# Rounding the weights of a core's own projections in half units instead of whole ones

## The chip, the cores and the metric

The kernel runs on one Trainium2 chip, as one program on all eight of its cores. The cores exchange nothing; each computes two of the sixteen 128-token blocks of the output and, for them, all keys and values that they need. The time is the device time of the slowest core, in microseconds (us). Engine names are those of the profile: PE is the matrix engine (PEld its weight loads), DVE the vector engine, ACT the scalar engine, POOL GpSimd, SP the queue that issues the DMAs.

## The reference, cut to what matters

One decoder layer on 2048 tokens of width 1024, in float32:

```python
h = rms_norm(x, g_norm) * (1.0 + scale) + shift      # scale, shift, gate from c @ w_ada
proj = h @ w_in                                      # one projection, cut by columns into
qa, ka, va, za, qb, kb, vb, fb, zb, ga, gb = split_cols(proj, IN_SPLITS)
att_a = sliding_window_gqa_sinks(rope(qa), rope(ka), va, sinks)     # 8 window heads
cum   = cumsum(log_sigmoid(fb + b_f))                               # forget gate
att_b = forgetting_attention(qb, kb, vb, cum)                       # 8 heads over all tokens
y_a, y_b = (att_a * silu(za)) @ w_o_swa, (att_b * silu(zb)) @ w_o_fox
x = x + gate * ((sigmoid(ga) * y_a + sigmoid(gb) * y_b) @ w_out)
return rms_norm(x, g_final)
```

The matrix engine reads operands rounded to a shorter float (fp32r), so each float32 product is computed as three: each operand is written as hi + lo, and hi·hi + hi·lo + lo·hi are accumulated. The hi part is the value rounded as it is copied, the lo part the difference.

## The kernel before, in words

Each core works in two stages. In the first, up to about 249 us of the profiled execution, it computes keys and values of all tokens. In the second it computes its own projections (queries, gate paths and merge gates of its two blocks), then eight window heads, eight forgetting heads, and the output products.

The weights of the second stage come in **units** of 128 rows by 1024 columns (512 KB), numbered `u`. A unit holds two groups of 128 rows of a 512-column tile of `w_in`, so its columns 0 to 511 (half 0) and 512 to 1023 (half 1) enter different products. Units 18 to 49 (`U_TILE` to `U_OA - 1`) are the 32 units of the eight own projection tiles, four units to a tile. Each passes through these steps, on five engines:

- SP loads it into one of three `raw` buffers (`load_unit`), once the unit three before has been read by everyone.
- ACT rounds it into `wd_hi`, one of two buffers (`hi_unit`, line 1246, waits by `wait_unit_free` for all products of the unit two before).
- DVE subtracts to get the lo part of half 0 into `wd_lo`, POOL that of half 1 (`lo_unit`, line 591). Both wait for `unit_hi`.
- PE multiplies: per half six matmuls of 512 columns (lines 906 to 908: hi·hi, hi·lo, lo·hi, for each of two blocks), through `own_products`. Half 0 waits for DVE's part and half 1 for POOL's. After half 1 it increments `unit_done`.

`second_stage()` writes one order of steps by hand, and each engine walks through this same list, doing what in a step is its own. A tile's list is a `piece` (one half's products) per step, after every second piece a `split` of the unit two further on, and small steps of other work between: `log_forget` 0, 1 and 2 (the log of the forget gate: an exponential and a logarithm on ACT, each with a table load, and a chain of small DVE operations, lines 1655 to 1669), `forget_sums` and `forget_cum` (the cumulative sum on PE), `rope_k` (keys turned by position, DVE lines 1705 to 1710), `forget_lo` (DVE line 1674, which gives `c_lo`; the first transposes `turn_k`, PE line 1084, wait for it), `rope_q` and transposes of queries. Nothing overtakes on an engine: DVE reaches the lo part of unit 22 only after the chain of `log_forget` 2, which its list has ahead of it. The split of unit 20 stands behind `log_forget` 0, that of unit 21 behind `log_forget` 1, that of unit 22 behind `log_forget` 2. The tiles 0 to 3 are computed so; the pieces of tiles 4 to 7 are spread between the steps of the window heads.

Of the kernel before, what the change touches and what calls it, by code (L numbers as in the profile page):

```python
# [21 lines left out]
ACT = mybir.ActivationFunctionType  # L22
# [17 lines left out]
CH = 512  # L40
# [26 lines left out]
U_TILE = 18  # L67
U_OA = U_TILE + 4 * len(TILES)
# [7 lines left out]
WD = 2  # L76
# [188 lines left out]
def build(nc, I, out):  # L265
# [19 lines left out]
    maxima = [x for x in order if x[0] == "score" and (HEADS[x[1]][0] == SWA or x[2] in (1, 5))]  # L285
    no_m = {(x[1], x[2] // 5): n for n, x in enumerate(maxima)}
    split_units = [u for u in range(UNITS) if u not in WG]
    split_no = {u: n for n, u in enumerate(split_units)}

    LATE_WV = WV[2:]  # L290
    raw_units = [u for u in range(UNITS) if u not in LATE_WV and u not in OWN_RAW]
# [19 lines left out]
    def sem(name):  # L311
        return stack.enter_context(nc.semaphore(name))

    with ExitStack() as stack:
# [117 lines left out]
        out_unit_loaded = [sem(f"out_unit_loaded{i}") for i in range(len(OWN_RAW))]  # L432
        late_loaded = [sem(f"late_value_unit_loaded{i}") for i in range(2)]
        unit_hi = sem("unit_hi")
        unit_lo = sem("unit_lo_by_pool")
        unit_lo_v = sem("unit_lo_by_vector")
        gate_used = sem("gate_unit_used")
# [112 lines left out]
        def wd_of(part, u):  # L550

            n = u - U_LATE
            if n >= 0 and n % 4 < 2:
                k = 4 * (n % 4) + 2 * part
                return h_own[:, k:k + 2, :].rearrange("p k c -> p (k c)")
            return (wd_hi if part == 0 else wd_lo)[:, wd_no[u] % WD, :]

        def raw_of(u):
            if u in OWN_RAW:

                k = u - U_OUT
                if k < 2:
                    return res[:, k, :]
                return p[:, 1, (k - 2) * D:(k - 1) * D] if k < 5 else p[:, 0, 2 * D:3 * D]
            if u in LATE_WV:
                return ada_w[:, 2 + u - LATE_WV[0]].rearrange("p a k -> p (a k)")[:, 0:2 * VF]
            return raw[:, raw_no[u] % RAW, 0:(2 * VF if u in WV else 2 * CH)]
# [18 lines left out]
        def lo_unit(eng, engine, done, u, half=None):  # L586

            hi, lo = unit_parts(u)
            cols = slice(0, hi.shape[-1]) if half is None else slice(half * CH, (half + 1) * CH)
            eng.wait_ge(unit_hi, split_no[u] + 1)  # L590
            engine.tensor_tensor(lo[:, cols], raw_of(u)[:, cols], f32(hi[:, cols]), ALU.subtract).then_inc(done, 1)  # L591

        def wait_unit_free(eng, u):

            n = wd_no.get(u, 0)
            if U_LATE <= u < U_LATE + 2:

                eng.wait_ge(used_p, len(value_no))
            elif u >= U_LATE:
                eng.wait_ge(unit_done, products_of(u - 4))  # L600
            elif WD <= n < 2 * WD:

                eng.wait_ge(a_done, 4)
            elif n >= WD:
                eng.wait_ge(unit_done, products_of(u - WD))

        def products_of(u):

            return wd_no[u] - len(WA) + 1

        def wait_raw(eng, u):
            if u in LATE_WV:
                eng.wait_ge(late_loaded[u - LATE_WV[0]], 16)
            elif u in OWN_RAW:
                eng.wait_ge(out_unit_loaded[u - U_OUT], 16)
            else:
                eng.wait_ge(raw_loaded[raw_no[u] % RAW], 16 * (raw_no[u] // RAW + 1))
# [13 lines left out]
        with nc.Block() as block:  # L631
# [271 lines left out]
            def _(pe):  # L903
# [153 lines left out]
                for at, (step, *what) in enumerate(order):  # L1057
                    key = (step, *what)
                    if step == "piece":
                        d, uu, kk = what  # L1060
                        u, k = U_TILE + 4 * d + uu, 2 * uu + kk
                        if k == 0:
# [3 lines left out]
                            elif d:  # L1066
# [2 lines left out]
                        last = own_products(u, lambda b: tile_bank[d] + b,  # L1069
                                            lambda b: (h_own[:, k, b * P:(b + 1) * P], h_own[:, k, PT_ + b * P:PT_ + (b + 1) * P]),  # L1070
                                            kk, k == 0, k == KT - 1)
                        if kk:
                            last.then_inc(unit_done, 1)
                    elif step == "forget_sums":
                        forget_sums()
                    elif step == "forget_cum":
# [165 lines left out]
            def _(act):  # L1242
                def hi_unit(u):
                    wait_raw(act, u)
                    wait_unit_free(act, u)
                    nc.scalar.activation(unit_parts(u)[0], raw_of(u), ACT.Copy).then_inc(unit_hi, 1)  # L1246

# [664 lines left out]
```

## Time and profile before

| | us |
|---|---|
| time before, median of 3 runs | 504.19 (503.51 to 522.33) |
| profiled execution | 506.11 |
| span of its slowest core (core 6) | 504.4 |
| spans of the other cores | 497.8 to 503.7 |

| engine, core 6 | busy, us | share of the span |
|---|---|---|
| PE | 453.5 | 90% |
| DVE | 349.1 | 69% |
| ACT | 243.3 | 48% |
| POOL | 169.9 | 34% |

The profile page shows one execution, on its slowest core. Its own time, 506.11 us, is 1.7 us more than the span of that core, and 1.9 us more than the median of the timed runs. A row of a timeline has the start in us, the duration, the engine, the line of the kernel and the operation with its tiles; in square brackets behind it is how long the engine had been idle, and what ended the idle time. A duration of a matmul includes its way through the array, so consecutive ones overlap, and it is the distance between their starts that counts.

### The profile page before, as it was taken

Reading aid. Unit: us, or ns where it says so; the run is one execution under the profiler, and the core shown is the slowest. Engines: PE = TensorE matmul, PEld = TensorE weight load, DVE = VectorE, ACT = ScalarE, POOL = GpSimd, SP = SyncE. Lnnn points to the kernel's source line nnn. Section 1 sums busy time; section 2 is a strip of 40 time slices with the busy share of each in tenths; the row PEclk is TensorE's granted clock in tenths of the full one; section 3 lists DMA queues with packets and bytes.
Section 4 is the critical chain, followed back from the end, with each engine's and each line's share of the span. In section 5 each row is a group of like instructions: output and inputs, shape, how many; then the busy total and the mean of one; then the engine's idle time right before and its main releaser. Section 6 shows DMA issues by size and latency. Waiting matters only on the chain. (4 is left out here: it accounts for less than half of the span.)

```text
span 504.4 us, 7617 instructions; the slowest of 8 cores (497.8 to 504.4 us)
## 1 busy us (share of the span) xinstructions
PE 453.5 (90%) x2654; PEld 386.4 (77%) x2654; DVE 349.1 (69%) x690; ACT 243.3 (48%) x461; POOL 169.9 (34%) x200
## 2 busy tenths in 40 slices
PE   2665989999999999999979999999998999999993
PEld 0543987999898989899957877788866777777782
DVE  1587687647877777684578544656669999847756
ACT  2411644513232425142373466676578876775432
POOL 3000051101111111104044674678734635246550
PEclk9995899999999999999998999999999999999997
DMA  7977827473465655533353454378775657816802
GB/s 229 321 239 258 306 52 212 107 242 95 126 233 142 210 167 170 152 99 92 108 183 125 147 172 150 116 262 288 245 263 179 242 181 252 324 43 211 331 0 83
DMA packets 47903, 92.72 MB, mean 184 GB/s; under 512 B 5157, under 2 KB 32229, under 8 KB 44518
## 3 DMA queue, kind: packets, MB, share of 16 engines
q1 hardware_dynamic: 47866, 92.24, 56.7%
q8 instruction: 21, 0.34, 0.3%
q14 instruction: 16, 0.13, 0.1%
HBM read 72.15 MB, written 20.07 MB: 183 GB/s over the span
## 5 line engine op out<-in xcount | busy, mean ns | idle before, releaser
L591 POOL TENSOR_TENSOR wd_lo<-raw,wd_hi 128x512 fp32r<-128x512 f32 (+1 forms) x40 | 64.8, 1620 | 68.0 <-ACT wd_hi L1246 67.3
L829 POOL TENSOR_TENSOR k_lo<-k_sum,k_hi 128x256 fp32r<-128x256 f32 x32 | 23.4, 741 | 187.4 <-ACT k_hi L1283 168.6
L938 PE MATMUL ps<-h_ring,wk_hi 128*128 128x512 f32 x224 | 79.4, 397 | 2.2 <-DVE k_sum L1522 2.2
L906 PE MATMUL ps<-wv_hi,h_ring 128*128 128x264 f32 (+1 forms) x224 | 63.8, 285 | 0.0
L907 PE MATMUL ps<-wv_lo,h_ring 128*128 128x264 f32 (+1 forms) x224 | 63.2, 282 | 0.0
L908 PE MATMUL ps<-wv_hi,h_ring 128*128 128x264 f32 (+1 forms) x224 | 63.2, 282 | 0.0
L939 PE MATMUL ps<-h_ring,wk_lo 128*128 128x256 f32 x224 | 62.6, 280 | 0.0
L906 PE MATMUL ps<-wd_hi,h_own 128*128 128x512 f32 (+1 forms) x144 | 58.0, 403 | 4.6 <-DVE wd_lo L591 3.1
L591 DVE TENSOR_TENSOR wd_lo<-raw,wd_hi 128x512 fp32r<-128x512 f32 x38 | 31.4, 828 | 42.5 <-ACT wd_hi L1246 42.3
L1246 ACT ACTIVATE wd_hi<-raw 128x1024 fp32r<-128x1024 f32 x40 | 42.0, 1056 | 33.2 <-PE ps L908 30.5
L908 PE MATMUL ps<-wd_hi,h_own 128*128 128x512 f32 (+1 forms) x144 | 55.9, 388 | 0.0
L907 PE MATMUL ps<-wd_lo,h_own 128*128 128x512 f32 (+1 forms) x144 | 55.8, 388 | 0.0
L1283 ACT ACTIVATE k_hi<-k_sum 128x256 fp32r<-128x256 f32 x32 | 13.4, 418 | 78.5 <-DVE k_sum L1522 78.5
L938 PEld LDWEIGHTS ps<-h_ring,wk_hi 128*128 128x128 f32 x224 | 42.0, 187 | 11.8 <-DVE k_sum L1522 2.5
L939 PEld LDWEIGHTS ps<-h_ring,wk_lo 128*128 128x128 f32 x224 | 42.3, 189 | 0.0
L906 PEld LDWEIGHTS ps<-wv_hi,h_ring 128*128 128x128 f32 x224 | 42.2, 188 | 0.0
L907 PEld LDWEIGHTS ps<-wv_lo,h_ring 128*128 128x128 f32 x224 | 42.2, 188 | 0.0
L908 PEld LDWEIGHTS ps<-wv_hi,h_ring 128*128 128x128 f32 x224 | 42.1, 188 | 0.0
L1522 DVE TENSOR_REDUCE k_sum<-ps 128x256 f32<-128x512 f32 x32 | 21.5, 686 | 29.8 <-PE ps L939 29.0
L1747 DVE TENSOR_TENSOR h_own<-ps,h_own 128x512 fp32r<-128x512 f32 x48 | 32.7, 684 | 9.4 <-ACT h_own L1436 9.2
L1160 PE MATMUL ps<-ident,p 128*128 128x128 f32 x224 | 33.9, 273 | 3.7 <-DVE h_own L1747 2.1
L1160 PEld LDWEIGHTS ps<-ident,p 128*128 128x128 f32 x224 | 26.8, 141 | 12.2 <-DVE h_own L1747 4.1
(256 smaller groups left out, 1093.0 us busy)
## 6 DMA issues: line engine op xcount, KB each, us to landing
raw<-in_w_units SPq DMA_DIRECT2D x56, 512.0 KB, 4.8
ada_w<-in_ada_t SPq DMA_DIRECT2D x8, 1025.0 KB, 17.1
xt<-in_x_t SPq DMA_DIRECT2D x8, 1024.0 KB, 8.1
v_parts<-v_st SPq DMA_DIRECT2D x16, 512.0 KB, 3.6
kA<-k_parts SPq DMA_DIRECT2D x8, 1024.0 KB
v<-v_parts SPq DMA_DIRECT2D x8, 1024.0 KB, 6.1
k_parts<-k_hi SPq DMA_DIRECT2D x64, 64.0 KB, 2.3
k_parts<-k_lo SPq DMA_DIRECT2D x64, 64.0 KB, 2.3
```

The costliest lines, as they stand in the source:

```text
L591: engine.tensor_tensor(lo[:, cols], raw_of(u)[:, cols], f32(hi[:, cols]), ALU.subtract).then_inc(done, 1)
L829: gp.tensor_tensor(k_lo[:, idx % K_RING, :], k_sum[:, idx % 2, :], f32(k_hi[:, idx % K_RING, :]), ALU.subtract).then_inc(k_lo_ready, 1)
L906: nc.tensor.matmul(o, hi, w_hi, start=begin, stop=False)
L907: nc.tensor.matmul(o, hi, w_lo, start=False, stop=False)
L908: return nc.tensor.matmul(o, lo, w_hi, start=False, stop=end)
L938: nc.tensor.matmul(o, wk_hi[:, k, cols], h[:, k, :], start=(k == 0), stop=False)
L939: return nc.tensor.matmul(o[:, 0:PT_], wk_lo[:, k, cols], h[:, k, 0:PT_], start=False, stop=(k == KT - 1))
L1160: last = nc.tensor.transpose(ps[:, turn_bank[key], s * P:(s + 1) * P], p[:, i % 2, a:a + P], ident[:])
L1246: nc.scalar.activation(unit_parts(u)[0], raw_of(u), ACT.Copy).then_inc(unit_hi, 1)
L1283: nc.scalar.activation(k_hi[:, idx % K_RING, :], k_sum[:, idx % 2, :], ACT.Copy).then_inc(k_hi_ready, 1)
L1522: nc.vector.tensor_reduce(k_sum[:, idx % 2, :], src, AX.X, ALU.add).then_inc(k_summed, 1)
L1747: nc.vector.tensor_tensor(pt_of(n)[:, :, 1, :], ps[:, turn_bank[key], :].rearrange("p (s t) -> p s t", s=4), f32(pt_of(n)[:, :, 0, :]), AL ...
```

## The change

Each of the 32 units of the own projections is rounded by two instructions of 512 columns instead of one of 1024. A new semaphore `tile_hi` counts halves. The first half waits only until the first half's products of the unit two before are done (a second new semaphore, `first_half_done`, which PE increments after each half 0); the second waits, as the whole did, for all products of that unit. The first two units, 18 and 19, wait as before. The lo parts of DVE and POOL each wait for the rounding of their own half. The other units (key, value, window, output weights) keep the whole rounding and the semaphore `unit_hi`, renumbered.

```diff
     split_units = [u for u in range(UNITS) if u not in WG]
-    split_no = {u: n for n, u in enumerate(split_units)}
+    tile_units = range(U_TILE, U_OA)
+    hi_no = {u: n for n, u in enumerate(u for u in split_units if u not in tile_units)}
...
         unit_hi = sem("unit_hi")
+        tile_hi = sem("tile_unit_half_hi")
+        first_half_done = sem("tile_unit_first_half_products_done")
...
             cols = slice(0, hi.shape[-1]) if half is None else slice(half * CH, (half + 1) * CH)
-            eng.wait_ge(unit_hi, split_no[u] + 1)
+            if u in tile_units:
+                eng.wait_ge(tile_hi, 2 * (u - U_TILE) + half + 1)
+            else:
+                eng.wait_ge(unit_hi, hi_no[u] + 1)
             engine.tensor_tensor(lo[:, cols], raw_of(u)[:, cols], f32(hi[:, cols]), ALU.subtract).then_inc(done, 1)
...
-                        if kk:
-                            last.then_inc(unit_done, 1)
+                        last.then_inc(unit_done if kk else first_half_done, 1)
...
                 def hi_unit(u):
                     wait_raw(act, u)
+                    if u in tile_units:
+                        for half in range(2):
+                            cols = slice(half * CH, (half + 1) * CH)
+                            if half == 0 and u >= U_TILE + WD:
+                                act.wait_ge(first_half_done, products_of(u - WD))
+                            else:
+                                wait_unit_free(act, u)
+                            nc.scalar.activation(wd_of(0, u)[:, cols], raw_of(u)[:, cols], ACT.Copy).then_inc(tile_hi, 1)
+                        return
                     wait_unit_free(act, u)
                     nc.scalar.activation(unit_parts(u)[0], raw_of(u), ACT.Copy).then_inc(unit_hi, 1)
```

Two places of ACT's order show it. The first is the start of the second stage, units 20, 21 and 22 around the logarithm of the forget gate (`soft`; in brackets the semaphores waited for). Before:

```order
L1354 ACTIVATE soft<-soft 128x128 [waits logit_ready]
L1246 ACTIVATE wd_hi<-raw 128x1024 [waits unit_products_done,raw_loaded0]
L1357 ACT_TABLE_LOAD
L1357 ACTIVATE soft<-soft 128x128 [waits one_plus_exp_ready]
L1246 ACTIVATE wd_hi<-raw 128x1024 [waits unit_products_done,raw_loaded1]
L1246 ACTIVATE wd_hi<-raw 128x1024 [waits unit_products_done,raw_loaded2]
```

And with the change:

```order
L1368 ACTIVATE soft<-soft 128x128 [waits logit_ready]
L1257 ACTIVATE wd_hi<-raw 128x512 [waits tile_unit_first_half_products_done,raw_loaded0]
L1257 ACTIVATE wd_hi<-raw 128x512 [waits unit_products_done]
L1371 ACT_TABLE_LOAD
L1371 ACTIVATE soft<-soft 128x128 [waits one_plus_exp_ready]
L1257 ACTIVATE wd_hi<-raw 128x512 [waits tile_unit_first_half_products_done,raw_loaded1]
L1257 ACTIVATE wd_hi<-raw 128x512 [waits unit_products_done]
L1257 ACTIVATE wd_hi<-raw 128x512 [waits tile_unit_first_half_products_done,raw_loaded2]
L1257 ACTIVATE wd_hi<-raw 128x512 [waits unit_products_done]
```

Nothing has changed places; each rounding is two, and only the second of them keeps the old wait. On DVE, at the same place, the order and the operations are the same and only the semaphore of the lo parts is another. Before:

```order
L591 TENSOR_TENSOR wd_lo<-raw,wd_hi 128x512 [waits unit_hi]
L1659 TENSOR_SCALAR soft<-soft 128x128 [waits forget_exp_ready]
L591 TENSOR_TENSOR wd_lo<-raw,wd_hi 128x512 [waits unit_hi]
L1662 TENSOR_SCALAR soft<-soft 128x128 [waits ln_ready]
L1663 TENSOR_SCALAR soft<-soft 128x128 [waits dve_steps]
```

And with the change:

```order
L597 TENSOR_TENSOR wd_lo<-raw,wd_hi 128x512 [waits tile_unit_half_hi]
L1673 TENSOR_SCALAR soft<-soft 128x128 [waits forget_exp_ready]
L597 TENSOR_TENSOR wd_lo<-raw,wd_hi 128x512 [waits tile_unit_half_hi]
L1676 TENSOR_SCALAR soft<-soft 128x128 [waits ln_ready]
L1677 TENSOR_SCALAR soft<-soft 128x128 [waits dve_steps]
```

The lo parts of units 20 and 21 still stand ahead of the operations of the forget gate that follow them.

## Rows read from the trace of the kernel before

**Rows 1.** The page, part 1: busy time of PE and PEld.

```profile
PE 453.5 (90%) x2654; PEld 386.4 (77%) x2654; DVE 349.1 (69%) x690; ACT 243.3 (48%) x461; POOL 169.9 (34%) x200
```

**Rows 2.** Busy time by stretch, core 6: us, engines, clock (PEclk), DMA share, GB/s.

```profile
263.60:276.60 13.00, 12.10 (x43) 9.43 (x43) 10.79 (x22) 4.81 (x9) 6.37 (x6) 0.76 0.34 122
276.60:312.80 36.20, 35.75 (x179) 28.78 (x179) 18.67 (x30) 20.19 (x29) 23.00 (x18) 1.00 0.44 153
313.00:365.90 52.90, 52.34 (x272) 43.46 (x272) 33.87 (x66) 33.85 (x68) 39.50 (x45) 1.00 0.68 225
```

**Rows 3.** Waits, 240 to 372 us: us in total, times, longest.

```profile
ACT wd_hi L1246 <- PE ps L908: 26.4, 19, 2.3
PE ps L906 <- DVE wd_lo L591: 3.1, 2, 2.8
```

**Rows 4.** Timeline of PE, core 6, around its waits.

```profile
257.71 0.50 PE L906 MATMUL ps<-wd_hi,h_own 128*128 128x512 f32 x1 [0.21 <-DVE wd_lo L591]
...
260.38 0.39 PE L908 MATMUL ps<-wd_hi,h_own 128*128 128x512 f32 x1
263.61 0.77 PE L906 MATMUL ps<-wd_hi,h_own 128*128 128x512 f32 x1 [2.85 <-DVE wd_lo L591]
...
276.58 0.63 PE L1084 MATMUL ps<-ident,p 128*128 128x128 f32 x4 [0.89 <-DVE c_lo L1674]
...
296.01 0.50 PE L906 MATMUL ps<-wd_hi,h_own 128*128 128x512 f32 x1 [0.35 <-POOL wd_lo L591]
```

**Rows 5.** Timeline of ACT, core 6: units 20, 21, 22 and 29.

```profile
252.62 1.04 ACT L1246 ACTIVATE wd_hi<-raw 128x1024 fp32r<-128x1024 f32 x1
...
255.67 0.31 ACT L1357 ACTIVATE soft<-soft 128x128 f32<-128x128 f32 x1 [0.71 <-DVE soft L1659]
255.89 1.04 ACT L1246 ACTIVATE wd_hi<-raw 128x1024 fp32r<-128x1024 f32 x1
257.60 1.06 ACT L1246 ACTIVATE wd_hi<-raw 128x1024 fp32r<-128x1024 f32 x1 [0.67 <-PE ps L908]
...
287.57 1.06 ACT L1246 ACTIVATE wd_hi<-raw 128x1024 fp32r<-128x1024 f32 x1 [2.69 <-DMA raw<-in_w_units]
```

**Rows 6.** The page, part 5: ACT's shorter rounding, of 256 columns.

```profile
L1283 ACT ACTIVATE k_hi<-k_sum 128x256 fp32r<-128x256 f32 x32 | 13.4, 418 | 78.5 <-DVE k_sum L1522 78.5
```

**Rows 7.** Timeline of DVE, core 6, 253 to 276 us.

```profile
253.70 0.69 DVE L591 TENSOR_TENSOR wd_lo<-raw,wd_hi 128x512 fp32r<-128x512 f32 x1 [3.29 <-ACT wd_hi L1246]
254.30 1.33 DVE L1659 TENSOR_SCALAR soft<-soft 128x128 f32<-128x128 f32 x1
256.96 0.69 DVE L591 TENSOR_TENSOR wd_lo<-raw,wd_hi 128x512 fp32r<-128x512 f32 x1 [1.33 <-ACT wd_hi L1246]
257.57 1.32 DVE L1662 TENSOR_SCALAR soft<-soft 128x128 f32<-128x128 f32 x1
258.92 1.32 DVE L1663 TENSOR_SCALAR soft<-soft 128x128 f32<-128x128 f32 x1
...
262.78 0.68 DVE L591 TENSOR_TENSOR wd_lo<-raw,wd_hi 128x512 fp32r<-128x512 f32 x1
...
270.76 1.81 DVE L591 TENSOR_TENSOR wd_lo<-raw,wd_hi 128x512 fp32r<-128x512 f32 x1 [1.52 <-ACT wd_hi L1246]
...
274.34 1.69 DVE L591 TENSOR_TENSOR wd_lo<-raw,wd_hi 128x512 fp32r<-128x512 f32 x1
```

**Rows 8.** Timeline of POOL, core 6: lo parts of units 20, 21 and 22, then 30, 31.

```profile
253.74 1.81 POOL L591 TENSOR_TENSOR wd_lo<-raw,wd_hi 128x512 fp32r<-128x512 f32 x1 [14.29 <-ACT wd_hi L1246]
257.07 3.09 POOL L591 TENSOR_TENSOR wd_lo<-raw,wd_hi 128x512 fp32r<-128x512 f32 x2 [1.52 <-ACT wd_hi L1246]
...
294.67 3.04 POOL L591 TENSOR_TENSOR wd_lo<-raw,wd_hi 128x512 fp32r<-128x512 f32 x2
```

**Rows 9.** Timeline of PE, core 7, at the same places as Rows 4.

```profile
259.61 0.47 PE L906 MATMUL ps<-wd_hi,h_own 128*128 128x512 f32 x1 [2.84 <-DVE wd_lo L591]
...
271.07 0.63 PE L1084 MATMUL ps<-ident,p 128*128 128x128 f32 x4 [0.99 <-DVE c_lo L1674]
```

**Rows 10.** Spans and mean granted clock of cores 6 and 7.

```profile
core 6: 504.4 us, clock 0.970
core 7: 498.2 us, clock 0.993
```

## The prediction, made before the changed kernel was run

> **What bounds the kernel now.** I read four views. The page's part 1 first [rows 1]: PE is busy 90% of the span, every other engine 69% or less, so a change pays only by shortening a wait of PE or by raising its clock. Second, the waits [rows 3]. ACT's rounding waits for products 26.4 us in all, 19 times, and this is the wait that the change relaxes. But an engine that waits for PE because it is ahead of PE costs nothing. What counts is PE's own wait for a lo part: 3.1 us in two places, of which one is 2.8 us. Third, the stretches [rows 2]: from 313.0 to 365.9 us, where the units of tiles 4 to 7 are rounded beside the window heads, PE is busy 52.34 of 52.90 us, and from 276.6 to 312.8 it is busy 35.75 of 36.20 us. There is nothing to win there. The one stretch with slack ends at the first transposes of keys, at 276.6 us. Last the timelines of that stretch.
>
> PE shows these waits [rows 4]: 0.21 us at 257.71 (unit 21), 2.85 us at 263.61 (unit 22, for DVE's lo part), 0.89 us at 276.58 (for `c_lo`), 0.35 us at 296.01 (unit 30, for POOL's lo part). Behind the 2.85 us, PE's clock falls: the granted clock is 0.76 from 263.6 to 276.6 us [rows 2], so in 0.48 of the stretch PE ran at 1.2 instead of 2.4 GHz, which costs (1 − 0.76) × 13.0 = 3.1 us.
>
> **Why unit 22 is late.** It is not its rounding: ACT began that at 257.60 and was done by 258.66 [rows 5]. DVE reached the lo part only at 262.78 [rows 7], since its list has the chain of `log_forget` 2 ahead, from 257.57 to 262.78, 5.2 us. The chain follows the lo part of unit 21, that follows the rounding of unit 21 at 255.89, that follows the logarithm at 255.67, which had waited 0.71 us for DVE's L1659, and that stands behind the lo part of unit 20 [rows 5, 7]. So the change acts through this loop.
>
> Three one-instruction steps in it take 1.32 or 1.33 us for 128 columns [rows 7], and each ends as a POOL lo part ends: POOL's first one ends at 253.74 + 1.81 = 255.55 and L1659 at 255.63; its pair of 3.09 us ends at 260.16 and L1663 at 260.24 [rows 7, 8]. A POOL lo part that has begun holds up the DVE operation behind it.
>
> **The change, part by part.**
>
> *Cost of a rounding.* 1024 columns take 1.06 us [rows 5], 256 take 0.418 [rows 6]; on a line between them 512 take 0.63 us. At most a unit costs 2 × 0.63 − 1.06 = 0.20 us more on ACT, 32 units 6.4 us. At least it costs nothing more. Back to back they overlap: the rounding that starts at 255.89 follows a logarithm of 0.31 us that starts at 255.67, 0.09 us before its end. I take 0.20 − 0.09 = 0.11 us a unit, 3.5 us of ACT in all. ACT is busy 20.19 of 36.20 us and 33.85 of 52.90 us in the stretches concerned [rows 2], so this lies beside PE's work; the cover is PE's own products, and if it were gone the price would be the 6.4 us at most.
>
> Here a page speaks against the change. By the Trainium skill (ScalarE: Activation LUTs, section on the ACTIVATE instruction's cost), an instruction of N columns takes 186 ns + 0.833·N ns and neighbours overlap by about 93 ns, so by the page a split costs 93 ns a unit; the sum would carry 3.0 us on ACT instead of 3.5. The trace agrees: 186 + 0.833 × 1024 is 1039 ns, and the rows have 1.04 to 1.06 us.
>
> *PE's added increments and the renamed semaphores.* One increment on a matmul that is there anyway, 32 times: nothing, hidden in the matmul. *Queues:* no DMA, nor SP's order, changes; SP may load a unit's successor as soon as both lo parts are done, which is never later than before.
>
> *Units 20 and 21 (254 to 258 us).* The rounding of unit 20 starts at 252.62 in either case, since ACT is busy until then [rows 5]. Its first half ends at 253.25 instead of 253.66, and DVE's lo part starts at about 253.29 instead of 253.70. Its second half ends at 252.62 + 0.54 + 0.63 = 253.79, so POOL starts about where it did, 253.86. L1659 is ready when DVE's lo part is past its 0.60 us, at 253.89. If POOL's part is first, POOL runs its 1.29 us undisturbed (1.81 in the rows contain a wait of 0.5 for DVE's part), until 255.15; L1659 ends at 255.23, 0.4 us earlier than 255.63. The logarithm and the rounding of unit 21 follow 0.4 us earlier, at 255.49; its first half is done at 256.12, and DVE's lo part starts at 256.16 instead of 256.96, 0.8 us earlier. By the same working POOL's lo part of 21 ends at 258.0, that of 22 at 259.3, the chain's blocked operations end at 259.4 instead of 260.24, and unit 22's lo part starts **0.8 us** earlier. If DVE's operation comes first at each place, only POOL's 2 × 1.29 us from about 256.7 on stay in the chain, and the lo part comes 1.4 us earlier. Less than 0.8 happens only if the first half's rounding took longer than 0.63 us. I take 0.9 us, near the first, since POOL's instruction and DVE's are within 0.03 us of each other and POOL won all three times in the rows. PE's 0.21 us at 257.71 is inside this: PE then waits at unit 22 instead, where the wait stays about 2.4 us.
>
> *Unit 22 to the transposes.* From 263.61 to 276.58 are 12.97 us. PE works 12.97 − 0.89 = 12.1 of them. The end is set by DVE, which gives `c_lo`. In this part DVE's lo part of unit 24 waited 1.52 us for its rounding and then took 1.81 us, and that of unit 25 took 1.69, against 0.69 for one that POOL doesn't hold up [rows 7]. With the change the first half of 24 is rounded after half the products of unit 22, so DVE finds it ready and starts before POOL does. 1.52 + 1.12 + 1.00 = 3.6 us are at stake, and 0.89 are enough: `c_lo` is then there when PE comes. The gain is between 0.0 (if POOL blocks elsewhere in the chain) and **0.89 us**, and I take 0.9, because the margin is four times what is needed. What is late next is PE itself.
>
> *Unit 30.* 0.35 us of wait, 0.5 with what the first matmul after it loses. POOL is late there because unit 29's rounding came at 287.57, 2.69 us held up by its load [rows 4, 5, 8], and that load stands on SP behind the stores of `c_lo`. With `c_lo` earlier it goes: 0.0 to 0.5 us. On other cores there is no such wait, so I take 0.3.
>
> *Sum:* 0.9 + 0.9 + 0.3 = 2.1 us, from bounds of 0.8 and 1.4 + 0.9 + 0.5 = 2.8. Against the profiled execution 506.11 − 2.1 = 504.0; that execution was 1.9 us over the median, and the median is what the forecast is for: 504.19 − 2.1 = **502.1 us**, 0.4% less.
>
> **The rivals.**
>
> 1. *The clock stays up.* The 2.85 us become 2.4 or less, and the fall of the clock doesn't follow. For it: core 7 had 2.84 us of the same wait [rows 9] and needed 11.46 us to the transposes where core 6 needed 12.97; its mean clock is 0.993 against 0.970 [rows 10]. Against it: core 7 shows that the wait's length alone doesn't decide, and 2.4 us is not much less. Without the fall DVE's chain bounds: core 7 waited 0.99 us for `c_lo` still. PE's work there is 12.97 − 0.89 − 3.1 = 9.0 us, so at most 3.1 us more are won, 499.0 us; I take about 2 more, 500.1, as DVE's chain is not that short.
> The Trainium skill (SBUF — State Buffer, on the shared port pair) has it that whichever of a DVE and a GpSimd operation is issued first holds the pair and the other blocks fully. By that rule, if DVE's half came first everywhere, the first term would be 1.4 instead of 0.9. The trace agrees in kind, with its 0.69 against 1.81 us.
>
> 2. *Nothing moves.* The rounding is not what PE waits for, and POOL, now starting beside the operations of the chain instead of beside a lo part, gives back what the first half gained. For it: 26.4 us of relaxed wait are almost all slack [rows 3], and three operations of 1.3 us are at POOL's mercy. Time 504.2 us. The same result comes if the change's halves don't begin earlier because ACT is never free earlier.
>
> 3. *Slower: ACT becomes the bound beside the window heads.* There ACT has exponentials and copies in one queue with 16 units' rounding. If ACT decided PE's start at each, the full 0.20 us a unit would show: 16 × 0.20 = 3.2 us, and with no gain ahead 507.4 us. It decides from the point at which ACT's busy time, 33.85 + 3.2, reaches PE's 52.34 of 52.90 us [rows 2]. It is 15 us away, which speaks against it.
>
> 4. *The fall of the clock lasts longer or falls on another core*, because its place has shifted: core 6 lost 3.1 us there, others may now, and the gain of 2.1 is mostly given back: 503 to 505 us.
>
> **How the numbers follow.** Forecast 0.58 (501.2 to 503.3), clock stays up 0.15 (498.8 to 501.0), nothing 0.13 (503.7 to 504.8), slower 0.05 (507.4), clock worse 0.09. The range 499.2 to 504.5 leaves out the slower case, the lowest part of the first rival and the highest part of the fourth. A change under about 2% (10 us) can't be told from none by a measurement of this kernel; no case reaches it, so within 2% is 0.97.
>
> **What would show it.** Unit 22's first matmul comes 0.8 to 1.4 us earlier against unit 20's; L1659 ends earlier, and whether it is 1.3 us long tells who won against POOL. The lo parts of units 24 and 25 take 0.69 us on DVE, without idle time before 24. PE has no wait at the first transposes. The two roundings of a unit start 0.54 us apart where nothing is waited for. From 313 us on, nothing changes but the offset. Wrong would be: a DVE operation of the chain that takes longer than 1.4 us, a new wait of PE for ACT in the window heads, or a rounding of 512 columns that takes over 0.7 us.

## The result and the profile after

The changed kernel took 503.1 us in the median, the kernel before 504.19. Their ratio is 0.9959 (95% interval 0.9940 to 0.9978), on 504.19 us 2.1 us less (1.1 to 3.0); it is taken from the fast executions alone, since in some executions of either kernel the cores of one die run at a lower granted clock and need over ten us longer. Forecast were 502.1 us and 2.1 us less. That the two numbers agree is luck: of the sum's three terms one held, one was worth less than half of its price and one failed, and two gains that the sum did not have made up for them. The profiled execution took 502.75 us, its slowest core (core 5) 501.0.

The page after, parts 1 and 5, as [rows 1] for before:

```profile
PE 452.2 (90%) x2654; PEld 386.1 (77%) x2654; DVE 348.1 (69%) x690; ACT 247.2 (49%) x493; POOL 163.2 (33%) x200
L597 POOL TENSOR_TENSOR wd_lo<-raw,wd_hi 128x512 fp32r<-128x512 f32 (+1 forms) x40 | 57.6, 1441 | 71.6 <-ACT wd_hi L1257 59.8
L1257 ACT ACTIVATE wd_hi<-raw 128x512 fp32r<-128x512 f32 x64 | 38.4, 626 | 22.4 <-PE ps L914 18.1
```

ACT's 32 more roundings cost 247.2 − 243.3 = 3.9 us, 0.12 a unit (forecast 0.11), a half 0.626 us (forecast 0.63).

The eight cores enter the second stage at different times, so each is measured from its own first product of unit 18. From the starts in PE's timelines come four stretches, one behind the other: A to the first product of unit 22, B to the first transposes of keys, C to the first scores of the forgetting heads, D to the first output product. The end is SP's issue of the last store of the result. Behind D all kernels are alike. The rows "again" are a second profile of each kernel.

| us (lowest to highest of 8 cores) | A | A+B | C | D | mean, unit 18 to the end |
|---|---|---|---|---|---|
| before | 14.83–14.91 | 26.29–27.80 | 83.96–84.60 | 81.37–81.46 | 251.92 |
| before, again | 14.83–15.96 | 26.30–27.80 | 83.91–84.35 | 81.40–81.48 | 252.07 |
| after | 13.95–16.60 | 25.42–28.94 | 83.46–85.40 | 80.54–80.62 | 250.90 |
| after, again | 12.90–15.15 | 24.98–26.73 | 83.48–84.84 | 80.54–81.14 | 249.99 |

Where nothing intervenes the change gains in all four: A 0.9, B 0.4, C 0.5, D 0.86 us, 2.7 in all. But A and C reach higher than before on some cores. The mean over the cores fell by 1.0 us in the first pair of profiles, of which A+B and C have only 0.1, and by 2.1 us in the second.

Timelines of core 5 after, first ACT, then POOL and DVE (start, duration, operation, in brackets the idle time and its end). Unit 18 began at 247.82 there, and at 248.78 on core 6 before:

```profile
251.66 1.14 ACT L1257 ACTIVATE wd_hi<-raw 128x512 fp32r<-128x512 f32 x2
252.82 1.28 ACT L1371 ACT_TABLE_LOAD   x1
254.29 0.31 ACT L1371 ACTIVATE soft<-soft 128x128 f32<-128x128 f32 x1 [0.19 <-DVE soft L1673]
254.69 2.42 ACT L1257 ACTIVATE wd_hi<-raw 128x512 fp32r<-128x512 f32 x4
```
```profile
252.88 1.30 POOL L597 TENSOR_TENSOR wd_lo<-raw,wd_hi 128x512 fp32r<-128x512 f32 x1 [14.39 <-ACT wd_hi L1257]
255.99 2.72 POOL L597 TENSOR_TENSOR wd_lo<-raw,wd_hi 128x512 fp32r<-128x512 f32 x2 [1.82 <-ACT wd_hi L1257]
267.47 1.27 POOL L597 TENSOR_TENSOR wd_lo<-raw,wd_hi 128x512 fp32r<-128x512 f32 x1 [1.22 <-ACT wd_hi L1257]
```
```profile
252.31 0.69 DVE L597 TENSOR_TENSOR wd_lo<-raw,wd_hi 128x512 fp32r<-128x512 f32 x1 [2.86 <-ACT wd_hi L1257]
252.92 1.34 DVE L1673 TENSOR_SCALAR soft<-soft 128x128 f32<-128x128 f32 x1
255.35 0.69 DVE L597 TENSOR_TENSOR wd_lo<-raw,wd_hi 128x512 fp32r<-128x512 f32 x1 [1.10 <-ACT wd_hi L1257]
255.97 0.22 DVE L1676 TENSOR_SCALAR soft<-soft 128x128 f32<-128x128 f32 x1
256.22 1.20 DVE L1677 TENSOR_SCALAR soft<-soft 128x128 f32<-128x128 f32 x1
257.46 1.40 DVE L1678 TENSOR_TENSOR soft<-soft 128x128 f32<-128x128 f32 x1
...
261.07 0.68 DVE L597 TENSOR_TENSOR wd_lo<-raw,wd_hi 128x512 fp32r<-128x512 f32 x1
...
267.57 1.72 DVE L597 TENSOR_TENSOR wd_lo<-raw,wd_hi 128x512 fp32r<-128x512 f32 x1
```

The loop runs as forecast: the logarithm comes 6.47 us after unit 18 (254.29 − 247.82) instead of 6.89 [rows 5], 0.42 earlier (forecast 0.4). POOL and DVE meet at 252.9, at 256.0 and at 267.5 us. POOL began first twice, and DVE's operation ends as POOL's does or behind it (267.47 + 1.27 = 268.74, and DVE's lo part, 1.72 instead of 0.69, at 269.29). At 255.97 DVE was first by 0.02 us, and its operation took 0.22 us; but POOL's two lo parts then held up the next two. The Trainium skill (SBUF — State Buffer, Who interferes with whom) says that whichever issues first has the shared pair for its whole instruction and the other blocks fully; the trace agrees at all three places.

PE on core 5, its waits at unit 22 and at the first transposes, and the stretch between:

```profile
261.90 0.47 PE L912 MATMUL ps<-wd_hi,h_own 128*128 128x512 f32 x1 [2.74 <-DVE wd_lo L597]
...
273.28 0.63 PE L1089 MATMUL ps<-ident,p 128*128 128x128 f32 x4 [0.51 <-DVE c_lo L1688]
```
```profile
261.90:273.28 11.38, 10.87 (x42) 8.55 (x43) 10.84 (x23) 5.46 (x12) 6.47 (x6) 0.85 0.42 139
```

The wait for `c_lo` did not go. DVE is busy 10.84 of 11.38 us, and 0.48 of the rest is the issue of one instruction: the list is full. The same stretch on two cores of the kernel before (us, then PE, PEld, DVE, ACT, POOL, clock):

```profile
259.61:271.07 11.46, 9.57 (x43) 7.28 (x43) 10.77 (x22) 4.87 (x9) 6.47 (x6) 1.00 0.37 138
```
```profile
259.47:271.29 11.82, 10.96 (x43) 8.49 (x43) 10.78 (x22) 4.74 (x9) 6.45 (x6) 0.86 0.40 134
```

On core 7 PE had a granted clock of 1.00 and took 9.57 us for what took it 10.96 on core 5 at 0.86, and the stretch is only 0.36 us shorter, since DVE needs 10.8 us either way. They are DVE's wait for the rounding of unit 24, which waits for PE's products of unit 22. On core 5 before:

```profile
265.51 1.80 DVE L591 TENSOR_TENSOR wd_lo<-raw,wd_hi 128x512 fp32r<-128x512 f32 x1 [0.38 <-ACT wd_hi L1246]
```

Before, DVE waited so for 0.31 to 0.44 us on the six cores at 0.86 or 0.87, 1.52 us on core 6 at 0.76 [rows 7], and not on core 7. With the change it waits on no core, and that is B's 0.4 us.

The new wait is ACT's. On six of eight cores the rounding of unit 21 waited for its load, 0.85 to 2.62 us, and on cores 1 and 5 PE waited for POOL at unit 30 (on core 2 for 0.36 us). ACT on core 2, then PE on core 5:

```profile
254.85 2.44 ACT L1257 ACTIVATE wd_hi<-raw 128x512 fp32r<-128x512 f32 x4 [2.62 <-DMA raw<-in_w_units]
```
```profile
294.02 0.50 PE L912 MATMUL ps<-wd_hi,h_own 128*128 128x512 f32 x1 [1.64 <-POOL wd_lo L597]
```

### The profile page after: what moved, and what is told of

It is laid out like the page before. It is cut to its first block and busy times, and to the rows that moved or that the text cites. A ratio compares the mean times of both kernels' runs of the same rounds, so it can differ in the third digit from the quotient of the medians.

```text
span 501.0 us, 7649 instructions; the slowest of 8 cores (495.6 to 501.0 us)
## 1 busy us (share of the span) xinstructions
PE 452.2 (90%) x2654; PEld 386.1 (77%) x2654; DVE 348.1 (69%) x690; ACT 247.2 (49%) x493; POOL 163.2 (33%) x200
## 5 line engine op out<-in xcount | busy, mean ns | idle before, releaser
L597 POOL TENSOR_TENSOR wd_lo<-raw,wd_hi 128x512 fp32r<-128x512 f32 (+1 forms) x40 | 57.6, 1441 | 71.6 <-ACT wd_hi L1257 59.8
L912 PE MATMUL ps<-wd_hi,h_own 128*128 128x512 f32 (+1 forms) x144 | 57.3, 398 | 5.5 <-POOL wd_lo L597 2.8
L914 PE MATMUL ps<-wd_hi,h_own 128*128 128x512 f32 (+1 forms) x144 | 55.4, 385 | 0.0
L1257 ACT ACTIVATE wd_hi<-raw 128x512 fp32r<-128x512 f32 x64 | 38.4, 626 | 22.4 <-PE ps L914 18.1
L912 PEld LDWEIGHTS ps<-wd_hi,h_own 128*128 128x128 f32 x144 | 27.4, 190 | 11.3 <-POOL wd_lo L597 3.4
```

The source lines that it names most:

```text
L912: nc.tensor.matmul(o, hi, w_hi, start=begin, stop=False)
L914: return nc.tensor.matmul(o, lo, w_hi, start=False, stop=end)
L1257: nc.scalar.activation(wd_of(0, u)[:, cols], raw_of(u)[:, cols], ACT.Copy).then_inc(tile_hi, 1)
```

## The experiments

Differences are against the changed kernel where nothing else is said. All ratios are to the kernel before.

**Both kernels profiled once more.**

> The kernel before, unchanged, profiled once more. In its first profile no core waited for the load of unit 21, in the first profile of the change six of eight did (0.9 to 2.6 us, landings 7 to 8 us after the issue instead of 5 to 6). Theory A, chance of the cores' phases: cores of one die that begin the second stage within 1 us of each other take each other's bandwidth, whichever kernel it is; then this run shows waits wherever three or four cores of a die are aligned, and none elsewhere. Theory B, the change causes it: no core of this run waits for that load. Without such waits the stretches of PE should be as before: 26.7 us from the first product of unit 18 to the transposes of keys, 84.0 from there to the first forgetting head's scores, 81.4 to the window branch's output products.

> The changed kernel once more. By theory A the waits for unit 21's load fall on other cores or vanish, by theory B six of eight cores show them again. On undisturbed cores both expect 25.4 us (unit 18 to the transposes), 83.5 (to the forgetting heads' scores) and 80.55 (to the output products of the window branch).

Measured: ACT waits for the load of unit 21 in the kernel before too, on cores 0, 5 and 6 (0.62 to 1.15 us), which theory B excluded, and in the repeat of the change on cores 1, 2, 3, 5 and 7 (0.30 to 1.44 us). SP issues this load 1.55 us after unit 18 on every core of all four profiles. It landed 6.48 to 7.15 and 6.63 to 8.33 us after unit 18 before, and 6.71 to 9.40 and 6.66 to 8.21 with the change. The change has ACT ready for it 0.4 us earlier, at about 6.7 instead of 7.1 us. So 0.4 us of each wait are the change's own; the rest is the spread of the landings, and that the change has a part in it isn't shown. Theory A isn't borne out either: in the repeat of the change core 1 had the longest wait, and by the cores' own times it began unit 18 at least 1.7 us before or after every other core of its die. Which traffic slows the loads stays open: on core 3 after, the DMA share behind the loads was 0.95 at 208 GB/s, on the undisturbed core 4 0.93 at 285 GB/s. A+B was 24.98 to 26.73 us in the repeat (before 26.30 to 27.80), D 80.54 to 80.62 on seven cores (81.40 to 81.48).

**The last tile alone, and the first two tiles alone.** Line 288, `range(U_TILE, U_OA)`:

```diff
-    tile_units = range(U_TILE, U_OA)
+    tile_units = range(U_OA - 4, U_OA)        # last_tile_only
+    tile_units = range(U_TILE, U_TILE + 8)    # first_tiles_only
```

> Only the four units of the last tile (46 to 49) are rounded in halves. Theory: 0.86 us of the gain arise at the first forgetting head, since half 0 of the last unit is rounded 1.3 us earlier, its lo part leaves DVE sooner, and DVE gets to the first maxima for which PE's scores wait. Then the stretch from the first scores to the output products takes 80.55 us here too, and the stretch before is unchanged at 26.7. Rival: those 0.86 us come from the state that the earlier units leave; then the stretch stays at 81.4. Time: 0.9 us under the kernel before by the theory, none by the rival.

> Only the eight units of the first two tiles (18 to 25) are rounded in halves. Theory: 25.4 us from unit 18 to the transposes, as with the whole change, and 81.4 us after the first forgetting head's scores, as before. Time: 1.3 us under the kernel before where the loads are in time. Rival, that the whole change is needed: 26.7 us.

Measured: last tile alone 0.9981 (0.9964 to 0.9999), D 80.54 to 80.60 on seven cores, A as before (14.80 at the lowest). First tiles alone 0.9975 (0.9958 to 0.9993), D 81.40 to 81.44, A+B from 24.99. These are two separate gains, of about 1.0 and 1.3 us. C's 0.5 us is in neither (83.89 and 83.95 at the lowest), so it is a third, of the units between. The place of the last tile's gain shows before (core 7: DVE, then PE) and after (core 4: DVE, then PE), at the first forgetting head:

```profile
356.07 1.04 DVE L591 TENSOR_TENSOR wd_lo<-raw,wd_hi 128x512 fp32r<-128x512 f32 x1 [1.09 <-ACT wd_hi L1246]
...
359.69 0.15 DVE L1742 TENSOR_REDUCE neg_m<-part_max 128x1 f32<-128x2 f32 x1
```
```profile
360.71 0.50 PE L1140 MATMUL ps<-kA,qA_fox 128*128 128x512 f32 x1 [0.61 <-ACT p L1426]
```
```profile
352.72 1.02 DVE L597 TENSOR_TENSOR wd_lo<-raw,wd_hi 128x512 fp32r<-128x512 f32 x1
...
357.14 0.15 DVE L1756 TENSOR_REDUCE neg_m<-part_max 128x1 f32<-128x2 f32 x1
```
```profile
358.25 0.41 PE L1145 MATMUL ps<-kA,qA_fox 128*128 128x512 f32 x1
```

The first score of the head starts at 355.07 before and at 353.38 after. From there the last lo part starts at +1.00 before and at −0.66 after, the maximum `neg_m`, on which the exponentials wait, is ready at 4.77 and 3.91, and PE goes on with the scores at 5.64 and 4.87. PE has to wait there, since the exponentials must free its banks; before it stood idle for 0.61 us by the trace, after not at all.

**Halves, but both with the old wait.**

```diff
-                            if half == 0 and u >= U_TILE + WD:
-                                act.wait_ge(first_half_done, products_of(u - WD))
-                            else:
-                                wait_unit_free(act, u)
+                            wait_unit_free(act, u)
```

> The rounding in two halves as in the change, but both halves wait until the whole unit two back is done. It separates the shorter instruction from the earlier start. Theory S (units 20 and 21 are rounded as soon as ACT is free, so the wait relaxed by the change had no part there; at the last tile the first half began 1.3 us earlier because of the relaxed wait): PE reaches unit 22 about 13.9 to 14.1 us after unit 18, as in the changed kernel (14.9 before), but the stretch from the first forgetting head to the last tile's output, 81.4 us before and 80.55 in the changed kernel, keeps at most half of its gain of 0.86 us: 81.0 to 81.4. Ratio to the kernel before about 0.9975. Rival E (everything comes from the earlier start): both stretches are as before, 14.9 and 81.4, ratio 1.000. Rival H (everything comes from the halves being shorter): both as in the changed kernel, ratio 0.996.

Measured: 0.9977 (0.9961 to 0.9994). A is 14.04 to 14.14 on the cores 3, 4, 5 and 7, D 81.04 to 81.11, and C comes down to 83.48. Theory S holds. The shorter instruction alone gives A and C; the relaxed wait matters at the last tile, where it gives 0.5 of 0.86 us, and on core 4, where PE's clock fell to 0.75 and DVE waited 1.08 us for the rounding of unit 24. C's part is PE's wait for the exponential of the first two window heads: 0.34 and 0.56 us before (core 7), 0.19 and 0.20 after (core 4):

```profile
306.90 0.63 PE L1160 MATMUL ps<-ident,p 128*128 128x128 f32 x4 [0.34 <-ACT p L1414]
...
312.04 0.63 PE L1160 MATMUL ps<-ident,p 128*128 128x128 f32 x4 [0.56 <-ACT p L1414]
```
```profile
305.59 0.63 PE L1165 MATMUL ps<-ident,p 128*128 128x128 f32 x4 [0.19 <-ACT p L1428]
...
310.37 0.63 PE L1165 MATMUL ps<-ident,p 128*128 128x128 f32 x4 [0.20 <-ACT p L1428]
```

The exponential had itself waited for DVE's maximum `neg_m`, and that stands in DVE's list behind a lo part, which waits for its rounding. At the second head, DVE and ACT on core 7 before, then on core 4 after:

```profile
307.92 0.69 DVE L591 TENSOR_TENSOR wd_lo<-raw,wd_hi 128x512 fp32r<-128x512 f32 x1 [2.22 <-ACT wd_hi L1246]
310.61 0.23 DVE L1736 TENSOR_SCALAR neg_m<-part_max,sink 128x2 f32<-128x2 f32 x1
310.88 0.47 ACT L1414 ACTIVATE p<-ps,neg_m 128x256 f32<-128x256 f32 x1 [2.50 <-DVE neg_m L1736]
```
```profile
306.18 0.69 DVE L597 TENSOR_TENSOR wd_lo<-raw,wd_hi 128x512 fp32r<-128x512 f32 x1 [1.79 <-ACT wd_hi L1257]
308.94 0.23 DVE L1750 TENSOR_SCALAR neg_m<-part_max,sink 128x2 f32<-128x2 f32 x1
309.21 0.47 ACT L1428 ACTIVATE p<-ps,neg_m 128x256 f32<-128x256 f32 x1 [2.05 <-DVE neg_m L1750]
```

Counted from the first product of the piece that PE works on meanwhile (308.06 and 306.75), the lo part starts 0.14 us before it, and 0.57 with the change, and `neg_m` is done 2.78 and 2.42 us after it: 0.36 us, as PE's wait.

**DVE takes POOL's lo parts of units 20, 21 and 22.**

```diff
+    WHOLE_LO = range(U_TILE + 2, U_TILE + 5)
-    pool_lo = [u for u in split_units if u not in WK and u not in WV]
+    pool_lo = [u for u in split_units if u not in WK and u not in WV and u not in WHOLE_LO]
...
-                        lo_unit(dv, nc.vector, unit_lo_v, what[0], 0)
+                        lo_unit(dv, nc.vector, unit_lo_v, what[0], None if what[0] in WHOLE_LO else 0)
```

> The changed kernel with DVE computing the whole lo part of units 20, 21 and 22, and POOL none of them, so that no lo part of POOL stands beside DVE's chain of log_forget. Theory P (a POOL lo part that has begun holds up the DVE operation behind it): the operations of the chain, L1659, L1663 and L1664 of the kernel before, take 0.2 to 0.35 us each instead of 1.2 to 1.4; DVE gains about 3 x 1.0 us and pays 2 x 0.5 us for the second halves ahead of unit 22, so PE's wait of 2.4 to 2.7 us at unit 22 shrinks by about 2 us and unit 22 begins about 12.0 us after unit 18 instead of 13.95. Rival (the operations are long by themselves or wait for a dependence): they still take 1.2 to 1.4 us and unit 22 begins 14.5 to 15 us after unit 18.

Measured: 504.24 us in a single execution (the kernel before 504.44 to 507.49 in that batch, 506.06 in the median), which can't be told from the changed kernel. DVE on core 7, where unit 18 began at 245.00:

```profile
251.16 0.22 DVE L1676 TENSOR_SCALAR soft<-soft 128x128 f32<-128x128 f32 x1
252.96 1.22 DVE L598 TENSOR_TENSOR wd_lo<-raw,wd_hi 128x1024 fp32r<-128x1024 f32 x1 [1.58 <-ACT wd_hi L1260]
254.10 0.22 DVE L1679 TENSOR_SCALAR soft<-soft 128x128 f32<-128x128 f32 x1
254.35 0.23 DVE L1680 TENSOR_SCALAR soft<-soft 128x128 f32<-128x128 f32 x1
254.62 0.29 DVE L1681 TENSOR_TENSOR soft<-soft 128x128 f32<-128x128 f32 x1
```

Its mechanism is theory P's: the operations that took 1.2 to 1.4 us take 0.22 to 0.29. Its time is not. Unit 22 begins at 13.3 to 13.8 us on five cores, not at 12.0, because a whole lo part waits for the second half of the rounding (here 1.58 us; 1.10 for the first half alone on core 5 of the change) and takes 1.22. And B grows from 11.4 to 12.4 us, with PE at full clock and DVE busy 11.83, so A+B is 25.7 at best, no shorter than with the change.

**POOL fills the rows of qB in DVE's place.** DVE's `memset` of 64 rows (1.76 us and 0.48 of issue, the first of `tile_out` 0) goes into POOL's list.

> The changed kernel with the fill of 64 rows of qB (1.76 us of DVE, with 0.5 us behind it) moved from DVE to POOL. Theory C (PE's wait of 0.5 to 1.0 us for c_lo at the first transposes is the length of DVE's list, whose lo parts of units 24 and 25 are late behind rope_k's operations and not behind their rounding): the wait goes, and the time from unit 22 to the first transposes falls from 11.4 us by the wait, to 10.5 to 10.9. Rival (POOL's fill holds DVE up as its lo parts do): the wait stays at 0.5 us or more and some operation of DVE beside the fill takes 1 us longer.

Measured: 504.08 us, again a single execution. B falls to 10.3 to 10.75 on six cores and the wait for `c_lo` is gone on five of them. Core 3:

```profile
264.48:275.20 10.72, 10.72 (x43) 8.66 (x44) 9.49 (x22) 4.99 (x11) 6.47 (x6) 0.84 0.50 148
```

PE is busy all 10.72 us and is the bound itself: theory C. On cores 6 and 7 ACT waited 3.7 and 2.6 us for the load of unit 21, more than was won. The Trainium skill (Perfetto Trace Analysis, Optimizing Scalar/DVE Operations) warns that moving work between DVE and GpSimd might not help, since they share a port. These two runs show both sides: taking lo parts from POOL gained nothing, giving it the fill gained 0.7 us of B.

**Both edits together.**

> The two edits together on the changed kernel: DVE computes the whole lo part of units 20, 21 and 22, and POOL fills the rows of qB. Theory P with theory C: from unit 18 to the first transposes 25.4 us of an undisturbed core become 25.4 - 2.0 - 0.5 = 22.9 us, and if PE's clock does not fall behind the shorter wait, up to 3 us less, 20 to 23 us; ratio to the kernel before 0.985 to 0.991. Rival L (a load of unit 21 or 22 that lands late bounds the stretch on most cores): the stretch falls by less than 1 us, ratio 0.995.

Measured: 0.9954 (0.9942 to 0.9966). A+B is 25.50 to 27.01 us on seven cores, and 25.50 on core 3, which waited for no load before the transposes. So neither account held: not 22.9 by P, and not the loads alone by L, though L's ratio was near. B is 11.83 to 11.87 with PE at full clock on those seven cores. DVE is busy 10.2 us of it and waits 1.6 us for the rounding of unit 23. Within the 10.2 us the lo parts of units 23 to 25 on POOL hold up DVE's `rope_k`, whose operations of 0.28 us take up to 1.40, as they did before (up to 1.38 on core 7), but for about 1 us more in all.

**The loads of units 21 and 22 ahead of the last store of v.** On SP they stood behind the store, which waits for its data.

```diff
                     for b in range(2):
+                        if n == NP - 1 and b == 1:
+                            for u in range(nxt, U_TILE + WD + RAW):
+                                load_unit(u)
                         store_v(n, b)
...
-                for u in range(nxt, U_TILE + WD + RAW):
-                    load_unit(u)
```

> The changed kernel with one thing moved: SP issues the loads of units 21 and 22 before the last store of v instead of behind it. In the changed kernel they are issued 1.6 us after unit 18's first product, 0.5 us behind that store, whose issue waits for its data until 1.1 us after unit 18, while their buffers are free some 6 us earlier. Theory Q (the late rounding of unit 21 on 6 of 8 cores is the landing of a load that stands behind that store): the loads are issued about 4 us earlier, ACT waits for no load before unit 21, and all eight cores need what the undisturbed core 4 needed, 25.4 us from unit 18 to the first transposes, or less (24.9 if unit 21 is rounded as soon as ACT is free), where they needed 25.4 to 28.9; ratio to the kernel before 0.992 to 0.995. Rival R (the loads are late because the core's reads and the store share the same bandwidth): the store of v is late in their place, the landing of both stays, and the stretch stays spread over 25 to 29 us; ratio 0.996.

Measured: 0.9939 (0.9919 to 0.9959). No core waited for the load of unit 21. A is 13.87 or 13.88 us on all eight cores (13.95 to 16.24 with the change alone), A+B 25.20 to 25.35. Theory Q holds by the profile; the timed ratio can't be told from the change alone, whose interval overlaps. A late load was not always a loss: on core 0 of the repeat of the change ACT waited 0.85 us for the load of unit 22, so POOL's two lo parts stood apart, L1678 between them took 0.29 us instead of 1.40, unit 22 came at 12.90 and A+B was 24.98. To place POOL's parts so on purpose was not tried. On most cores a late load was a loss. ACT on core 3, unit 18 at 246.43:

```profile
252.91 0.31 ACT L1372 ACTIVATE soft<-soft 128x128 f32<-128x128 f32 x1 [0.19 <-DVE soft L1674]
253.13 1.66 ACT L1258 ACTIVATE wd_hi<-raw 128x512 fp32r<-128x512 f32 x3
```

**The same move in the kernel before.**

> The kernel before, with whole roundings, and the loads of units 21 and 22 ahead of the last store of v. Theory B (in the kernel before the rounding of unit 21 waits for the logarithm and mostly not for its load; only the change made the load the last thing that it waits for): nearly nothing is gained, from unit 18 to unit 22 14.8 to 14.9 us on all cores and to the transposes 26.3 to 26.8, ratio 0.998 to 1.000. Rival G (the late load was a cost of the kernel before as well): ratio 0.994 to 0.996, as in the changed kernel with the same move, whose ratio of 0.994 would then be the loads' alone.

Measured: 0.9999 (0.9981 to 1.0018), A 14.82 to 14.84. Theory B: alone the move is worth nothing that the time shows. It takes away the late landings here as well (A up to 15.96 in the second profile of the kernel before), but these were on three of sixteen cores.

**Fill and loads together, and DVE with the whole lo parts of six units.** The first is the last two edits on the changed kernel. The second adds `WHOLE_LO = range(U_TILE + 2, U_TILE + 8)`.

> The changed kernel with the fill of qB on POOL and the loads of units 21 and 22 ahead of the last store of v. Theories C and Q together: no wait for c_lo, PE busy throughout the 10.3 to 10.8 us from unit 22 to the transposes, unit 22 at 13.9 us on every core, so 24.2 to 24.7 us from unit 18 to the transposes on all of them; ratio to the kernel before 0.990 to 0.993. Rival R: 24.2 to 29 us, by the core, ratio 0.995.

> The changed kernel with DVE computing the whole lo parts of units 20 to 25 and POOL none of them, the fill of qB on POOL and the two loads ahead of the store. In the kernel with three such units and the fill, DVE's list from unit 22 to c_lo took 10.2 us of work in 11.9, of which 3.2 us were added by POOL's lo parts beside it. Theory P: without them and with 2 or 3 x 0.53 us for the second halves the list gets 1.6 to 2.1 us shorter; PE waits 1.2 us at unit 22, its clock stays up, and from unit 18 to the transposes it needs 23.2 to 24.2 us; ratio to the kernel before 0.988 to 0.991. Rival F (a whole lo part has to wait for the second half of the rounding, 0.5 to 1.2 us later each time, and DVE stands still meanwhile): the list gets no shorter, 25.0 to 25.8 us, ratio 0.993 to 0.995.

Measured: 0.9932 (0.9909 to 0.9956) and 0.9943 (0.9921 to 0.9965). With fill and loads A is 13.88 and A+B 24.40 to 24.59 on every core, as forecast, and the mean from unit 18 to the end 248.38 us against 249.28 with the loads alone, 250.90 and 249.99 with the change and 251.92 and 252.07 before. This beats the kernel before; that it beats the change too is shown by these profiles and not by the timed ratios, whose intervals overlap. With six whole lo parts A+B is 24.16 to 25.43: B is 10.7 to 10.9, shorter as P has it, but DVE waited 2.0 to 2.1 us for unit 23's rounding on seven cores as F has it, and A was uneven (13.38 to 14.59).

## Why the number held though steps of it failed

- **Unit 22 earlier by 0.9 us** (0.8 to 1.4). Right, with its mechanism. Without a late load (A 13.88 against 14.83) it is 0.95 us; the logarithm 0.4, and unit 21's lo part 0.8 us earlier (253.78 − 246.43 = 7.35 us after unit 18 on core 3 of the kernel with the loads ahead, 8.18 before). POOL won the first meeting and lost the second by 0.02 us; the chain's next two operations were held up instead, and the 0.9 us stayed.
- **What it left out: the load of unit 21.** It looked at the semaphores that the rounding waits for and at the engine, not at the slack of the load, which the trace before shows nowhere as a wait. It had 0.4 us less to land in, and on six cores it landed 0.85 to 2.62 us too late, most of which is the spread of its landings. In the first profile this took more than the gain in A away in the mean (14.85 before, 15.10 after), in the second none of it (15.17 and 14.25).
- **Wait for `c_lo` gone, 0.9 us.** The step that failed: B gained 0.4 us, and the wait stayed at 0.5 to 1.0. The working had 1.52 + 1.12 + 1.00 us at stake on DVE [rows 7], rows of core 6 alone, where the clock was down to 0.76 and PE and ACT late. Of these the wait for unit 24's rounding did go, but it was 0.31 to 0.44 us on six cores and nothing on core 7. What POOL costs DVE did not go: the lo part of unit 24 took 1.72 us after (core 5), where it had taken 0.69 on core 7 before. DVE is busy 10.8 us in B as before, now without a gap. And since DVE's list sets both ends of B, starting it earlier shifts the wait and does not remove it.
- **Unit 30, 0.3 us.** Failed in sign on some cores. The load of unit 29 did not come early enough, and ACT reached it sooner: it was the last thing that the rounding waited for on two of eight cores in each profile before and on all eight in both after. That wait was 2.69 us at most before [rows 5] and 4.06 after, and PE's wait at unit 30, 0.35 us on one core before, was 1.64 us on core 5. With C's minimum 0.5 us lower and its maximum 0.8 higher the mean moved by 0.07.
- **"From 313 us on nothing changes."** Wrong twice, and in the change's favour: 0.86 us at the first forgetting head, and 0.36 us at the second window head. The stretch was called full because PE was busy 52.34 of 52.90 us [rows 2]; those 0.56 us of idle time were not looked up, and PE's wait at the first forgetting head (0.61 us, until 366.82 on core 6) begins 0.3 us behind the end of that row.
- **Rival 1, the clock stays up** was priced at 2 us or more. It did stay up, on cores 1, 2 and 3 after and on five cores of the repeat (1.00), and against 0.85 that was worth nothing: B 11.38 at 0.85 (core 5) and 11.58 at 1.00 (core 7 of the repeat). The price came from (1 − 0.76) × 13 us of PE's time, which counts only where PE is the bound. A part of it is real, though: at 0.76 B took 12.97 us where it took 11.86 at 0.86. Such a fall was on one core in each profile of the kernel before, and on none of sixteen with the change. As the time is that of the slowest core, and core 6 was that in the first profile, this may be in the timed gain; that it is, isn't shown.
- **Rival 3** (ACT the bound) did not show: PE waited less for ACT, not more. **Rival 2** (nothing moves) is out by the interval of the ratio. **Rival 4** (a longer fall of the clock elsewhere) did not show: no core after was under 0.85 in B.

The sum as it came about, 2.1 us by the timed ratio: 2.7 us (A 0.9, B 0.4, C 0.5, D 0.86) less what the loads of units 21 and 29 took on most cores. Timed by themselves, the last tile is worth 1.0 us and the first two 1.3, each with an interval of about 0.9 us to either side. Settled are those places. Open is what slows the loads on some cores, and whether the change has a part in it.

## What to carry to other kernels

Before pricing a step that starts earlier, list everything that it waits for, and for each what its slack is, on every core: an input that arrives a few tenths of a us before it is needed shows as no wait today and is the bound tomorrow. Price a wait by the core on which it is shortest as well as the slowest one; a row of the slowest core may show what is special to it. Halving an instruction on an engine that serves several others pays where something short and urgent stands behind it, even where the engine is idle half of the time.

## What the runs showed of the hardware

PE's granted clock changed stretch B as far as DVE had to wait for PE's products: 1.00 against 0.86 was 0.36 us of 11.8, with DVE the bound, and 0.86 against 0.76 was 1.1 us of 13.0. Whether POOL or DVE comes first was decided by 0.02 us once, and cost the loser up to 1.1 us (L1673, 1.34 against 0.22). The same load of 512 KB, issued at the same place on eight cores (1.55 us after unit 18), landed 4.9 to 7.9 us later over the four profiles of the two kernels. Issued 4.6 us earlier, ahead of the store that waits for its data (3.0 us before unit 18, core 3), it was waited for on no core, and A was alike on eight cores to 0.01 us.
